# Input projection reordered: queries and keys first, pool inputs behind them, values last

## The edit

The columns of the input projection are computed in the order queries, keys, pool inputs, values, and their weight units are laid out and released in that order. Queries, keys and values use banks 2 to 5 and the head sums banks 0 and 1; pool inputs stay in 6 and 7. VectorE scales all eight query and key chunks before it forms the four pool differences; in tile 1 the gains of another norm stand between the scalings. The norm sum of the next tile moves behind the second pool-input chunk (in tile 1 one stays early). Gate/up stages pick their banks by the chunk's number within the stage instead of a running number.

```diff
@@ -44,6 +44,7 @@
 
 
 MIX_ORDER = (4, 5, 6, 7, 0, 1, 2, 3)
+QK_BANKS = (2, 3, 4, 5)
 
 
 def build_program(S):
@@ -214,10 +215,10 @@
                 F = ffns.index((i, f))
                 return (p_wd, 10 * F + k + 1) if k < 10 else (p_dn, 8 * F + 8)
             if kind == "pr":
-                if k < 2:
-                    return p_u, 4 * i + 2 * k + 2
+                if k < 4:
+                    return p_qk, 8 * i + 2 * k + 2
                 if k < 6:
-                    return p_qk, 8 * i + 2 * (k - 2) + 2
+                    return p_u, 4 * i + 2 * (k - 4) + 2
                 return (p_v0, i + 1) if k == 6 else (p_v, 4 * i + 4)
             return (p_wo0, i + 1) if k == 0 else (p_wo, 8 * i + 2 + 2 * k)
 
@@ -281,11 +282,11 @@
         def sum_bank(i, n):
 
             if n == 0:
-                return 7 if i <= 2 else 5
+                return 7 if i <= 2 else 0
             if n == 1:
                 return 4 if i == 1 else 7
             if n == 2:
-                return 4 if i in (0, NT - 1) else 7
+                return {0: 1, NT - 1: 4}.get(i, 7)
             return 7 if i >= NT - 2 else 4
 
         def mix_bank(d):
@@ -377,13 +378,13 @@
 
                     if n >= 3:
                         e.wait_ge(v_hid, n - 2)
-                    e.activation(out=sg[:, n % 3, :], in_=bank[2 * (n % 3)], func=AF.Silu).then_inc(a_silu, 1)
+                    e.activation(out=sg[:, n % 3, :], in_=bank[2 * (j % 3)], func=AF.Silu).then_inc(a_silu, 1)
                     if following < NT and 11 <= j < 11 + NDC:
                         if j == 11:
                             x_loaded(e, following)
                         square(following, 0, j - 11)
 
-            def project(i, rooted):
+            def project(i, early, late):
 
                 def rinv_qk(fq):
                     n = 8 * i + fq
@@ -393,36 +394,37 @@
                         e.wait_ge(v_qk, n - 1)
                     elif i > 0:
                         e.wait_ge(v_att, NPAIR * i)
-                    e.activation(out=rr[:, fq % 2, :], in_=bank[4 + fq % 2], func=AF.Ln, scale=1.0 / 64,
+                    e.activation(out=rr[:, fq % 2, :], in_=bank[fq % 2], func=AF.Ln, scale=1.0 / 64,
                                  bias=epsc[:, 0:1]).then_inc(a_ln, 1)
                     e.wait_ge(a_ln, n + 1)
                     e.activation(out=rr[:, fq % 2, :], in_=rr[:, fq % 2, :], func=AF.Exp, scale=-0.5).then_inc(a_rr, 1)
 
+                for fq in range(8):
+                    n = 8 * i + fq
+                    e.wait_ge(p_qk, n + 1)
+
+                    if n >= 2:
+                        e.wait_ge(p_ss, n - 1)
+                    e.activation(out=sq[:, fq % 2, :], in_=bank[QK_BANKS[fq % 4]], func=AF.Square).then_inc(a_sq, 1)
+                    if fq == 0 and early is not None:
+                        root(*early)
+                    if fq > 0:
+                        rinv_qk(fq - 1)
+                rinv_qk(7)
                 for fu in range(4):
                     e.wait_ge(p_u, 4 * i + fu + 1)
 
                     if i > 0 and fu == 0:
                         e.wait_ge(v_dT, 5 * i)
                     e.activation(out=uT[:, fu, 16:16 + T], in_=bank[6 + fu % 2], func=AF.Copy).then_inc(a_u, 1)
-                    if fu == 1:
-                        if rooted is not None:
-                            root(*rooted)
-                for fq in range(8):
-                    n = 8 * i + fq
-                    e.wait_ge(p_qk, n + 1)
-
-                    if n >= 2:
-                        e.wait_ge(p_ss, n - 1)
-                    e.activation(out=sq[:, fq % 2, :], in_=bank[fq % 4], func=AF.Square).then_inc(a_sq, 1)
-                    if fq > 0:
-                        rinv_qk(fq - 1)
-                rinv_qk(7)
+                    if fu == 1 and late is not None:
+                        root(*late)
                 for g in range(4):
                     e.wait_ge(p_pool, 4 * i + g + 1)
                     e.activation(out=apT[:, 4 + g, :], in_=bank[6 + g % 2], func=AF.Copy,
                                  scale=prm[:, PSC + g:PSC + g + 1]).then_inc(a_pool, 1)
                     e.wait_ge(p_v, 4 * i + g + 1)
-                    e.activation(out=V[:, (i % 2) * 4 + g, :], in_=bank[g], func=AF.Copy).then_inc(a_v, 1)
+                    e.activation(out=V[:, (i % 2) * 4 + g, :], in_=bank[QK_BANKS[g]], func=AF.Copy).then_inc(a_v, 1)
 
             def down(i, f, c, n, lo, hi):
 
@@ -496,10 +498,10 @@
             down(0, 0, -1, 1, 0, 8)
             root(0, 1)
             gate(1, 0, NT)
-            project(0, None)
+            project(0, None, None)
             down(1, 0, 0, 1, 0, 8)
             mix(0, (1, 1), 2)
-            project(1, (0, 2))
+            project(1, (0, 2), None)
             gate(0, 1, 2)
             root(2, 0)
             down(0, 1, 1, 3, 0, 8)
@@ -510,7 +512,7 @@
                 down(c, 0, -1, 1, 0, 8)
                 root(c, 1)
                 gate(c - 1, 1, c + 1)
-                project(c, (c + 1, 0) if c + 1 < NT else None)
+                project(c, None, (c + 1, 0) if c + 1 < NT else None)
                 if c + 1 < NT:
                     down(c - 1, 1, c, 3, 0, 8)
                     mix(c, (c - 1, 3), 2)
@@ -572,7 +574,7 @@
                     n = F * NFC + j
                     e.wait_ge(p_up, n + 1)
                     e.wait_ge(a_silu, n + 1)
-                    e.tensor_tensor(out=hid[:, j, :], in0=sg[:, n % 3, :], in1=bank[2 * (n % 3) + 1],
+                    e.tensor_tensor(out=hid[:, j, :], in0=sg[:, n % 3, :], in1=bank[2 * (j % 3) + 1],
                                     op=ALU.mult).then_inc(v_hid, 1)
                     if trans is not None and j < NDC:
                         gained(*trans, j)
@@ -619,20 +621,16 @@
                     dest = qn[:, fq, :] if fq < 4 else kT[:, fq - 4, (i % 2) * T:(i % 2) * T + T]
                     gc = QG if fq < 4 else KG
                     e.wait_ge(a_rr, 8 * i + fq + 1)
-                    e.scalar_tensor_tensor(out=dest, in0=bank[fq % 4], scalar=prm[:, gc:gc + 1], in1=rr[:, fq % 2, :],
+                    e.scalar_tensor_tensor(out=dest, in0=bank[QK_BANKS[fq % 4]], scalar=prm[:, gc:gc + 1], in1=rr[:, fq % 2, :],
                                            op0=ALU.mult, op1=ALU.mult).then_inc(v_qk, 1)
 
-                pool(0)
-                pool(1)
-                pool(2)
-                scaled(0)
-                pool(3)
+                for fq in range(8):
+                    scaled(fq)
+                    if trans is not None:
+                        gained(*trans, fq)
+                for g in range(4):
+                    pool(g)
                 e.tensor_copy(out=uT[:, :, 0:16], in_=uT[:, :, T:T + 16]).then_inc(v_dT, 1)
-                for fq in range(1, 8):
-                    scaled(fq)
-                if trans is not None:
-                    for q in range(NDC):
-                        gained(*trans, q)
 
             def down(i, f, c, n, lo, hi, trans):
 
@@ -766,12 +764,12 @@
                     n = F * NFC + j
                     u = unit_at["gu", i, f, j]
                     w = blocks(u)
-                    b = 2 * (n % 3)
+                    b = 2 * (j % 3)
 
                     if j >= 3:
                         e.wait_ge(a_silu, n - 2)
                         e.wait_ge(v_hid, n - 2)
-                    for of, value in free[n % 3] if j < 3 else ():
+                    for of, value in free[j] if j < 3 else ():
                         e.wait_ge(of, value)
                     loaded(e, u)
                     for c in range(NDC):
@@ -804,6 +802,8 @@
                         e.wait_ge(v_qk, 8 * c + 8)
                         e.wait_ge(a_v, 4 * c + 4)
                         e.wait_ge(a_ln, 8 * c + 8)
+                        if 2 <= c < NT - 1:
+                            e.wait_ge(a_rl, root_of(c + 1, 0))
                     else:
                         e.wait_ge(a_exp, U)
                     for kb, d0, nd, at in columns_of(pieces)[0]:
@@ -871,54 +871,59 @@
                         if inside is not None and t + 1 == inside[0]:
                             summed(*inside[1])
 
-            def project(i, summing, free_u, free):
+            def project(i, early, late, free_qk, free):
                 h = hT[:, i % 2]
                 H = chunks_gained(i, 1)
-                for of, value in free_u:
+
+                def sums(fq):
+                    n = 8 * i + fq
+                    e.wait_ge(a_sq, n + 1)
+
+                    if fq >= 2:
+                        e.wait_ge(a_ln, n - 1)
+                    elif early is not None:
+                        e.wait_ge(a_rl, root_of(*early))
+                    e.matmul(bank[fq % 2], lhsT=bdiag, rhs=sq[:, fq % 2, :], start=True, stop=True).then_inc(p_ss, 1)
+
+                for of, value in free_qk:
                     e.wait_ge(of, value)
+                for fq in range(8):
```

(79 more changed lines are left out.)

## What the kernel has to compute

```python
proj = h @ w_in                                  # h = rmsnorm(x), 1024 -> 4 * 512
q, k, v, u = proj[..., :512], proj[..., 512:1024], proj[..., 1024:1536], proj[..., 1536:]
a = chunked_attention(rms_per_head(q), rms_per_head(k), v)   # 64-wide heads, 9 chunks of 64
# pool: trailing means over 2, 4, 8, 16 frames minus the frame, one 128x128 map per group
d = stack([win_sum(u_g, w) / count - u_g for g, w in enumerate((2, 4, 8, 16))])
p = einsum('bsgc,gcd->bsgd', d, pool_w) * pool_scale
x = x + concat([a, p]) @ w_out
```

## Where the time went without the edit

| what | value |
|---|---|
| median time (three runs, 2448.19 to 2899.31) | 2451.43 us |
| profiled execution, its own time | 2449.63 us |
| its span, slowest core | 2448.1 us (others from 2442.9) |
| PE (TensorE matmul) busy | 2355.3 us, 96% |
| DVE (VectorE) busy | 917.1 us, 37% |
| ACT (ScalarE) busy | 806.1 us, 33% |
| DMA queue with the weights | 82.3% of 16 engines |
| chain that ended last | PE 85%, ACT 5%, DVE 3% |

### Profiler output for the unedited kernel

One profiled execution on the slowest core, in us unless ns is written; L12 is line 12 of the kernel. 1 busy time (PEld: TensorE's weight loads), 2 busy tenths in 40 slices (PEclk: granted clock), 3 DMA queues, 4 the chain that ended last, 5 costly groups with the idle time before them and its releaser, 6 DMA issues.

```text
span 2448.1 us, 35570 instructions; the slowest of 8 cores (2442.9 to 2448.1 us)
## 1 busy us (share of the span) xinstructions
PE 2355.3 (96%) x12360; PEld 1070.4 (44%) x12360; DVE 917.1 (37%) x1431; ACT 806.1 (33%) x1233; POOL 331.4 (14%) x630
## 2 busy tenths in 40 slices
PE   5999989999999999999999999999999999999997
PEld 2444444444444444444444444444444444444443
DVE  2233362452344513445133442344423453223523
ACT  2322542531245212452125421254213542115411
POOL 1111111111110111101111011111111111111110
PEclk9999999999999999999999999999999999999999
DMA  9999679699995999959998599985999869997496
GB/s 185 187 171 157 102 118 147 109 167 182 164 147 92 185 173 158 146 90 189 172 161 139 96 195 170 158 136 91 200 174 153 132 103 181 156 153 118 80 169 150
DMA packets 97083, 364.34 MB, mean 149 GB/s; under 512 B 11152, under 2 KB 11408, under 8 KB 95888
## 3 DMA queue, kind: packets, MB, share of 16 engines
q0 software_dynamic: 90144, 327.39, 82.3%
q1 hardware_dynamic: 6768, 34.66, 4.2%
HBM read 672.59 MB, written 16.78 MB: 282 GB/s over the span
## 4 chain that ended last, share of the span: by engine, by line
PE 85%; ACT 5%; DVE 3%; issue 3%; DMA 3%; ACTq 0%; DVEq 0%; POOL 0%; SPq 0%; POOLq 0%
PE ps L780 24%; PE ps L783 24%; PE ps L859 24%; PE ps L888 2%; DMA wr<-w 2%; PE ps L813 2%; PE ps L836 2%; PE ps L916 2%; PE ps L944 1%; ACT rr L396 1%; PE ps L986 1%; PE ps L962 1%; PE ps L840 1%; PE ps L970 1%; ACT rr L399 1%
## 5 line engine op out<-in xcount | busy, mean ns | idle before, releaser
L780 PE MATMUL ps<-hT,wr 128*128 128x512 bf16 x2816 | 669.3, 380 | 10.8 <-DMA wr<-w 4.9
L783 PE MATMUL ps<-hT,wr 128*128 128x512 bf16 x2816 | 666.7, 380 | 0.0
L859 PE MATMUL ps<-hid,wr 128*128 128x512 bf16 x2816 | 639.9, 380 | 0.0
L334 POOL DMA_DIRECT2D wr<-w x624 | 330.0, 529 | 2075.3 <-PE ps L783 1039.4
L575 DVE TENSOR_TENSOR hid<-sg,ps 128x512 bf16<-128x512 f32 x352 | 241.7, 687 | 837.1 <-PE ps L783 793.4
L380 ACT ACTIVATE sg<-ps 128x512 f32<-128x512 f32 x352 | 208.5, 596 | 877.7 <-PE ps L780 876.6
L780 PEld LDWEIGHTS ps<-hT,wr 128*128 128x128 bf16 x2816 | 275.4, 98 | 347.7 <-issue 18.9
L783 PEld LDWEIGHTS ps<-hT,wr 128*128 128x128 bf16 x2816 | 275.9, 98 | 333.8 <-issue 2.8
L859 PEld LDWEIGHTS ps<-hid,wr 128*128 128x128 bf16 x2816 | 261.8, 98 | 323.3 <-issue 28.9
L359 ACT ACTIVATE sqr<-xres 128x512 f32<-128x512 f32 x224 | 139.6, 626 | 356.1 <-DVE xres L586 323.5
L586 DVE SCALAR_TENSOR_TENSOR xres<-ps,xres 128x512 f32<-128x512 f32 x128 | 87.9, 688 | 277.9 <-PE ps L859 277.0
(11 more groups left out here) (60 smaller groups left out, 1065.5 us busy)
## 6 DMA issues: line engine op xcount, KB each, us to landing
wr<-w POOLq DMA_DIRECT2D x624, 512.0 KB, 6.8
y<-xres SPq DMA_DIRECT2D x32, 512.0 KB, 10.5
xres<-x SPq DMA_DIRECT2D x7, 2048.0 KB, 15.2
xres<-x SPq DMA_DIRECT2D x4, 512.0 KB, 10.7
etab<-biasT SPq DMA_DIRECT2D x1, 1024.0 KB, 25.5
poolw_s<-poolw POOLq DMA_DIRECT2D x1, 128.0 KB, 34.0
cb_s<-cb POOLq DMA_DIRECT2D x1, 64.0 KB, 7.6
invc_s<-invc SPq DMA_DIRECT2D x1, 32.0 KB, 19.5
```

Of the source, the lines that this page charges most:

```text
L334: e.dma_start(out=wr[:, u % NW, :], in_=w_h[source(u)]).then_inc(s_w[u % NW], 16)
L780: ins = e.matmul(bank[b], lhsT=w[:, c, :], rhs=h[:, c, :], start=(c == 0), stop=(c == NDC - 1))
L783: ins = e.matmul(bank[b + 1], lhsT=w[:, NDC + c, :], rhs=h[:, c, :], start=(c == 0), stop=(c == NDC - 1))
L859: ins = e.matmul(bank[6 + d % 2], lhsT=blocks(unit_at["dn", i, f, t // 16])[:, t % 16, :], rhs=hid[:, fc, :], start=(fc == 0), stop=(fc == ...
```

## Forecast, written ahead of the run

TensorE, busy 96% of the span, was taken to bound the kernel, so only its waits could be won. 2451.4 - 2.3 (banks) - 2.5 (six tiles) + 1 (tiles 0 and 1) = 2447.6 us; predicted 2447, range 2437 to 2458.

## Measured

The kernel needs nearly the same time, 0.4% less.

The changed kernel took 2440.05 us (median of 6 runs, 2438.62 to 2441.3), the kernel before 2450.19 us beside it: the ratio is 0.996, 95% interval 0.995 to 0.997. Two of the six executions of the kernel before were in a slower state (2600.54 and 2899.31 us) that the ratio leaves out, and the other four have a median of 2448.9 us, so the change is worth 9 to 10 us. The profiled execution of the changed kernel has a span of 2438.4 us on its slowest core, against 2448.1.

What follows compares the result with a forecast made beforehand.

Steps and rivals of the forecast that it cites:

- The trade of one wait for another: Middle tile's projection: the wait moves from the keys to the last pool matmul, ending near 33.5 us; 0.4 us won.
- Step that was mis-sized: ScalarE: Projection: after its 1.28 us table load ScalarE does not catch up; waits of 0.5 us (head sum), 1.0 us (third pool-input chunk).
- Step that was missing: the last tile: Last tile's projection: given no term of its own, counted among six tiles at 0.4 us each, about 2.5 us together.
- The banks: Gate/up stages: the 2.3 us wait on banks the output projection empties last should go, as every stage starts on 0 and 1.
- Tiles 0 and 1: First two tiles: extra pool operations in tile 0 and an early root in tile 1, together perhaps 1 us worse.
- The strongest way to slower: Values and the following down projection wait for the whole pool chain: 3 us a tile, 24 us, about 2475 us.

## Review

### Why the prediction was right, and which of its terms were too small

The time lies in the range given (2437 to 2458 us) and within 2%, but the fall of 9 to 10 us is more than twice the 4 us that the sum came to. The mechanism was right; that the number held is owed to the width of the range, since two terms of the sum were too small.

**The main cause.** Before the change VectorE's program had a block of five linked pool steps, 4.0 us, between the scaling of query chunk 0 and that of chunk 1, and TensorE waited for the scaled query before it could reuse the bank: 17.1 us in eight waits. With only the scalings of chunks 1 to 3 put between those steps, and the order of the projection, the banks and ScalarE's program left alone, the waits were gone and the kernel took 2430.72 us, a ratio of 0.991 to before. So the main gain of the change comes from moving the pool steps out of the way of the scalings; 2.6 us more come from the banks (below). The whole is smaller than with the steps spread (about 10 against 21.8 us) because the change puts them at the end of the stage, where the last pool matmul waits for them. Compared stage by stage, spreading the steps is better by 8.6 us in tiles 0 and 1, where these waits are longest and a lower clock follows them, and by 5.7 us in tiles 2 to 6.

**The trade of one wait for another was right.** The prediction had the wait move from the keys to the last pool matmul, 33.5 us in place of 33.9 for a tile in the middle. In the trace after that wait is 1.41 us and the stage 33.15 us. (The prediction put the chain of fourteen pool steps at 11.4 us from a pitch of 0.80 us, which gives 11.2; the trace has 11.4, since from one group to the next the pitch is 0.87.) The removed waits of that stage before were 1.80 us (scaled query), 0.78 us (square of the last key) and 0.27 us (scaled last key), 2.85 in all; the new ones are 0.33, 0.25 and 1.41, 1.99 in all; the difference, 0.86 us, is about what tiles 2 to 6 gained (4.2 us in five tiles). With three steps taken out of the last pool group of the changed kernel, which leaves that part of the work out, the wait went and the kernel took 2423.16 us: the chain on VectorE is what ends the stage now.

**Step that was mis-sized: ScalarE.** The prediction said that ScalarE, which needs about as long for a chunk as TensorE, does not catch up after its table load of 1.28 us and makes the third pool-input chunk wait 1.0 us. That chunk waited 0.25 us in the tile shown, and 0.25 to 0.47 us over the eight. While it was late, ScalarE's squares started 1.78 us apart (1316.36, 1318.14), where TensorE needs 1.94 us for the nine matmuls of a chunk and its head sum; so it gained about 0.16 us a chunk. The last key was scaled 20.5 us after the start in place of 21, and the chain behind it ended at 31.8 us, not 32.4. In the trace of before the squares start 1.94 us apart (1323.43, 1325.37), but that is TensorE's pace, to which ScalarE is fed there. The load's length agrees with the Trainium skill, whose page "ScalarE activation tables: per-element evaluation and per-set limits", section "What a function is on this engine", gives 1283 ns for it; the trace has 1.28 us.

**Step that was missing: the last tile.** The prediction counted tile 7, the last, like the tiles in the middle, at 0.4 us; it gained 4.18 us. Before the change that tile had no norm of a next tile to root, so the table load of 1.28 us fell into the chain of its first query, and the wait for the scaled query grew from 1.80 to 3.06 us; the granted clock then fell from 2.4 to 1.2 GHz for 3.4 us, in which eight matmuls took 2.78 us in place of 1.89. With the table loaded early there, and nothing else changed, the clock stayed at full speed and the projection took 34.20 us in place of 37.30. The load is dear only behind the block of pool steps: with the scalings put between those steps and the load left where it was, that projection took 32.81 us, only 0.7 us more than a tile in the middle. In the changed kernel no wait of that tile is over 1.4 us, its clock stays at 1.0, and it takes 33.12 us. The row of waits before (17.1 us, 8 times, longest 3.3) held the hint: the longest was 3.3 us and the mean 2.1, where a tile in the middle has 1.80; the outliers were tile 0 (3.25) and tile 7 (3.06).

**The banks were right.** The prediction gave 2.3 us to gate/up stages that start on banks long empty. With that alone in the kernel before, the output projections of tiles 2 and 5 became 1.50 us shorter each and the stages behind them 0.19 us longer: 2.6 us, and another 0.6 us where the gate/up stage behind tile 1 had waited for the last copy of the pool matmuls' output; the ratio of 0.9987 (0.9975 to 0.9999) agrees.

**Tiles 0 and 1.** The prediction put them at 1 us worse together, for tile 0's extra pool steps and an early root in tile 1. Their projections and the stages behind them came to 1.15 us worse on the slowest cores (-1.29, +0.81, -0.13, +1.76), which is near, but the balance of terms that the prediction did not have: the last pool matmul waits 3.40 us in tile 0 and 2.08 us in tile 1, and in both cases the granted clock is at 1.2 GHz for 3.4 us afterwards. Before, tile 0 had such a fall too (behind a wait of 3.25 us for a scaled query) and the end of tile 1 had none; the last is the 1.76 us. That tile 1's longer wait comes from the gains put between its scalings is likely; no run shows it apart.

**The strongest way to slower** was that values and down projection would wait for the whole pool chain. That occurs where VectorE's order is changed without that of the projection: 2505.8 us, against 2450.43 beside it. In the change the pool-input matmuls, about 7 us, and the first half of the values, 3.5 us, stand between the last key and the first pool matmul and hide most of the chain.

On the cores compared, the terms are: tiles 2 to 6, -4.2 us; tile 7, -4.2 us; banks, -2.6 us; tiles 0 and 1, +1.15 us (the 0.6 us of the banks behind tile 1 is within it); together -9.8 us, where the spans differ by 9.7.

### What to carry to other kernels

When TensorE waits on an engine that is busy under 40% of the time, look at what stands ahead of the wanted instruction in that engine's program. A long chain of linked steps without a near deadline can be spread between the urgent ones, and this gave twice the gain of putting it at the end, where it sets the end of the stage. Work moved to the end of a stage should be summed there (last urgent step, plus chain, plus what must follow it) and set against the work that TensorE has left to hide it.

In a row of waits, compare the longest with the mean: an outlier stage has a reason of its own, and can bring nearly half of the gain. An engine's pace should be read where it is behind, not where it is being fed.

### What the runs showed of the hardware

A wait of TensorE that was 1.26 us longer came with a cost of 3.3 us, some 1.7 us of it the lower clock behind it. In the kernel before, 3.06 us of waiting before the last tile's sixth query and key chunk was followed by 3.4 us at 1.2 GHz, on all eight cores, while 1.80 us in the tiles in the middle was not, nor was 2.18 us in the last tile with the table loaded early.

The length of a wait does not settle it. The wait of 3.25 us in tile 0 of the kernel before was followed by 3.4 us at 1.2 GHz on five of the eight cores and by none on the other three, whose projection was 1.7 us shorter (35.8 against 37.4 us). The wait of 2.08 us at the end of tile 1 of the changed kernel was followed by such a fall on six cores of eight. So the same program has the fall on one core and not on another, and a single trace's price for a wait holds for its core alone.

With four waits of 0.49, 1.25, 2.04 and 2.3 to 2.9 us close together, in the run with VectorE's order alone, the clock of its slowest core was at 1.2 GHz for 6.8 us in each of the tiles 3 to 7, and the next stage, in which nothing was changed, took 0.7 to 1.3 us more. So a wait's price is read from the granted clock behind it as well.
